# Two hybrid decoder layers: order of gate products, transposes and value products in attention, and the engine that splits the third chunk

### What is the reference?

```python
u = x * (1.0 + sc1) + sh1
proj = u @ w_in                                  # q, k, v of both attentions, gates
y_nsa  = nsa_attention(...)  @ w_bn              # 8 heads: compressed + selected + window branch
y_diff = diff_attention(...) @ w_bd              # 4 heads, each p0 - lam * p1
g_a, g_b = jnp.split(jax.nn.sigmoid(g_m), 2, axis=-1)      # g_m: 2048 columns of proj
mix = (g_a * y_nsa + g_b * y_diff) @ w_o
x = layer_norm(ALPHA * x + (1.0 + g1) * mix, ln1_g, ln1_b)
u = x * (1.0 + sc2) + sh2
x = layer_norm(ALPHA * x + (1.0 + g2) * ((silu(a) * b) @ w_ffn_out), ln2_g, ln2_b)   # a, b = split(u @ w_ffn_in)
```

### Which lines change?

In the attention loop all gate products of a step stand between the masks and the transposes, and the values directly behind the transposes. Behind the normalizations, the low part of the third chunk is written by GpSimd, in the same two halves with the same two signals; VectorE waits for the second half before it goes on to the fourth chunk.

```diff
+            def rest_of(l, name):
+
+                n = split_job(l, name)
+                src = weights_in(pool, l, name)
+                hi, lo = split_slot(l, name)
+                pool.wait_ge(split_hi, n + 1)
+                for half, signal in enumerate((third_half, split_lo)):
+                    part = slice(half * SLOT // 2, (half + 1) * SLOT // 2)
+                    if half:
+                        pool.wait_ge(split_lo, n)
+                    nc.gpsimd.tensor_tensor(lo[:, part], src[:, part], hi[:, part].bitcast(fp32), ALU.subtract)\
+                        .then_inc(signal, 1)
...
             build_flats(0)
-            load_slices(NA, len(ADA_GROUPS) * KD)
+            load_slices(NA, ADA_FFN * KD + NA)
+            rest_of(0, FIRST_SPLIT[0])
+            load_slices(ADA_FFN * KD + NA, len(ADA_GROUPS) * KD)
+            rest_of(1, FIRST_SPLIT[1])
             build_flats(1)
+            rest_of(1, FIRST_SPLIT[0])
...
-                    if m in (1, 2):
-                        prepare_half(l + which, FIRST_SPLIT[which], m - 1)
                     if m:
                         sub_layer_low(n + 1, m - 1)
+                dve.wait_ge(split_lo, split_job(l + which, FIRST_SPLIT[which]) + 1)
                 prepare(l + which, FOURTH_SPLIT[which])
-
-            def prepare_half(l, name, half):
-
-                n, part = split_job(l, name), slice(half * SLOT // 2, (half + 1) * SLOT // 2)
-                src = weights_in(dve, l, name)
-                hi, lo = split_slot(l, name)
-                dve.wait_ge(split_hi, n + 1)
-                V.tensor_tensor(lo[:, part], src[:, part], hi[:, part].bitcast(fp32), ALU.subtract)\
-                    .then_inc((third_half, split_lo)[half], 1)
...
-                    for m, k in units if t == STEPS else units[:1]:
+                    for m, k in units:
                         merge_gate(l, m, k)
                     if 1 <= t <= STEPS:
                         turn(l, t - 1)
-                    for m, k in () if t == STEPS else units[1:]:
-                        merge_gate(l, m, k)
                     if t >= 2:
                         values(l, t - 2)
```

### What did one profiled run look like?

The page is one execution under the profiler, slowest core; times in us unless marked ns, Lnnn a source line. Parts: engine busy times, 40 slices in busy tenths (PEclk is TensorE's granted clock), DMA queues, the critical chain, the costliest instruction groups (busy, mean ns, idle before and its releaser), DMA issues.

```text
span 1624.1 us, 21232 instructions
## 1 busy us (share of the span) xinstructions
PE 1598.3 (98%) x8322; PEld 1266.8 (78%) x8322; DVE 1025.4 (63%) x1624; ACT 625.7 (39%) x1120; POOL 75.8 (5%) x133
## 2 busy tenths in 40 slices
PE   6999999999999999999999999999999999999997
PEld 3878776678878888888878877767887888888886
DVE  4677787869886666667575767776668433333344
ACT  2432454455263332222254335455535432222221
POOL 2400000000000011010010000000000000000000
PEclk9999999999999999999999999999999999999999
DMA  9954222235336666665326322111223333334322
GB/s 308 269 154 130 65 54 65 65 105 159 101 108 204 200 189 188 188 209 172 96 83 182 91 66 53 40 28 49 87 87 90 101 94 104 91 101 123 95 86 76
DMA packets 276818, 193.06 MB, mean 119 GB/s; under 512 B 6808, under 2 KB 263120, under 8 KB 276720
## 3 DMA queue, kind: packets, MB, share of 16 engines
q1 hardware_dynamic: 264112, 147.95, 31.5%
q0 software_dynamic: 12608, 43.77, 9.0%
HBM read 189.59 MB, written 2.10 MB: 118 GB/s over the span
## 4 chain that ended last, share of the span: by engine, by line
PE 93%; DVE 4%; ACT 1%; issue 1%; DMA 1%; SPq 0%; DVEq 0%; ACTq 0%
PE banks L1685 24%; PE banks L1687 23%; PE banks L1686 23%; PE banks L1866 3%; PE banks L1835 3%; PE banks L1894 2%; PE banks L1771 1%; PE banks L1841 1%; PE banks L1773 1%; PE banks L1772 1%; PE banks L1845 1%; PE banks L1900 1%; PE banks L1786 1%; PE banks L1758 1%; PE banks L1754 1%
## 5 line engine op out<-in xcount | busy, mean ns | idle before, releaser
L1685 PE MATMUL banks<-u_hi,w_hi 128*128 128x512 f32 x1112 | 449.9, 405 | 2.2 <-DVE u_lo L1283 2.1
L1037 DVE TENSOR_TENSOR w_lo<-ring,w_hi 128x1024 fp32r<-128x1024 f32 (+3 forms) x239 | 286.8, 1201 | 251.8 <-ACT w_hi L760 250.8
L1687 PE MATMUL banks<-u_hi,w_lo 128*128 128x512 f32 x1112 | 434.0, 390 | 0.0
L1686 PE MATMUL banks<-u_lo,w_hi 128*128 128x512 f32 x1112 | 433.9, 390 | 0.0
L760 ACT ACTIVATE w_hi<-ring 128x1024 fp32r<-128x1024 f32 (+2 forms) x242 | 250.0, 1033 | 155.6 <-PE banks L1687 86.1
L1685 PEld LDWEIGHTS banks<-u_hi,w_hi 128*128 128x128 f32 x1112 | 209.2, 188 | 45.2 <-issue 5.1
L1687 PEld LDWEIGHTS banks<-u_hi,w_lo 128*128 128x128 f32 x1112 | 208.9, 188 | 44.6
L1686 PEld LDWEIGHTS banks<-u_lo,w_hi 128*128 128x128 f32 x1112 | 209.6, 189 | 36.4
L930 ACT ACTIVATE probs<-banks,neg_max 128x128 f32<-128x128 f32 (+3 forms) x192 | 99.0, 524 | 151.4 <-DVE neg_max L1487 151.4
L1686 PE MATMUL banks<-h_lo,w_hi 128*128 128x512 f32 x352 | 137.0, 389 | 0.0
L1687 PE MATMUL banks<-h_hi,w_lo 128*128 128x512 f32 x352 | 137.0, 389 | 0.0
(11 more groups left out here) (274 smaller groups left out, 2233.8 us busy)
## 6 DMA issues: line engine op xcount, KB each, us to landing
ring<-in_w_ffn_in_dram SPq DMA_DIRECT2D x88, 512.0 KB, 3.9
ada_ring<-in_w_ada_dram POOLq DMA_DIRECT2D x80, 512.0 KB, 4.3
ring<-in_w_in_dram SPq DMA_DIRECT2D x72, 512.0 KB, 3.8
ring<-in_w_ffn_out_dram SPq DMA_DIRECT2D x32, 448.0 KB, 3.9
ada_first<-in_w_ada_dram SPq DMA_DIRECT2D x16, 512.0 KB, 7.8
ring<-in_w_out_dram SPq DMA_DIRECT2D x16, 512.0 KB, 4.1
ring<-in_w_ffn_out_dram SPq DMA_DIRECT2D x16, 512.0 KB, 4.2
w<-in_cmp_w_k_dram SPq DMA_DIRECT2D x8, 512.0 KB, 6.3
```

What stands on the lines that cost most here:

```text
L1037: V.tensor_tensor(lo, src, hi.bitcast(fp32), ALU.subtract).then_inc(split_lo, 1)
L1685: M(bank, wh[:, block], sh[:, k, :], start=start, stop=False)
L1686: M(bank, wh[:, block], sl[:, k, :], start=False, stop=False)
L1687: return M(bank, wl[:, block], sh[:, k, :], start=False, stop=stop)
```

### How long did it take before?

| | |
|---|---|
| median of 3 runs | 1626.29 us (1626.04 to 1626.45) |
| profiled execution, its own time | 1625.86 us |
| its span | 1624.1 us |
| mean granted TensorE clock | 0.996 |
| PE busy | 1598.3 us (98%), 8322 matmuls |
| DVE busy | 1025.4 us (63%) |
| ACT busy | 625.7 us (39%) |
| POOL busy | 75.8 us (5%) |
| DVE busy from 262 to 420 us (most of it attention of the first layer) | 121.14 of 158 us |

### What was predicted before the run?

TensorE was taken to set the pace where the change acts, busy in 98% of the span at full clock. 1626.3 - 2.4 - 1.1 = 1622.8 us, with 0.6 us given back: 1623.4 us, range 1619.3 to 1627.3.

### Faster or slower?

New time over old: 1.0041, so close to no change.

| | before | after |
|---|---|---|
| median, runs beside each other | 1626.13 us (5 runs) | 1632.99 us (5 runs) |
| ratio | | 1.0041, 95% interval 1.003 to 1.0052 |
| span of the profiled execution | 1624.1 us | 1631.2 us |
| mean granted TensorE clock | 0.996 | 0.996 |

What follows compares the result with a forecast made beforehand.

Steps and rivals of the forecast that it cites:

- Step 1: Attention, NSA steps: half of the 0.08 to 0.10 us gate-to-value gap goes behind transposes, 48 x 0.05 = 2.4 us saved.
- Step 2: Attention: VectorE gets its transposed block 0.7 to 1.4 us later, but scores await ScalarE's exponentials, which do not need the transposes.
- Step 3: Attention and normalization: VectorE has slack on average; 0.6 us given back for its later copies and contention with GpSimd.
- Step 4: Normalizations: without VectorE's third-chunk half of 0.69 us, a 0.37 us gap before low products closes at three boundaries, 1.1 us saved.
- Step 5: Normalizations: GpSimd needs about 2 us for each half, both with several us before their use.
- The stated way to slower: Attention: VectorE loses 0.7 us in 48 NSA steps, a fifth reaching gate weights or scores, gap whole: about 1632 us; slower 0.11.

### Why was the prediction wrong?

The forecast was 1623.4 us and faster; the kernel took 1632.99 us against 1626.13, 0.41% slower.

**The main cause.** With all gate products of a step in front of them, the transposes come 0.7 us and more later. VectorE issues in a fixed order: scale the probabilities of the last step, take the maxima of this one, copy the transposed block, then scale again. Waiting for the later transposes, it idled 26.3 us instead of 9.2 before its copies in the first attention, and everything behind the copy came later: scaling, the next maxima, ScalarE's exponentials, and so TensorE's next scores but one. TensorE waited 8.2 us in all for exponentials in the trace of the change, 0.3 us before. The new order alone took 1635.08 us against 1626.23, 8.9 us slower. With ScalarE making all the copies and the order still new, it took 1624.43 us against 1626.16. That shows the copy as the way by which the loss came. VectorE having less to do does not explain it: with the old order and the copies of the NSA steps on ScalarE the kernel took 1625.94 us against 1626.23, only 0.3 us less, while the same copies in the new order took off 6.8 us.

The Trainium skill (Perfetto Trace Analysis, Tensor Engine Instruction) calls the instruction queues of ScalarE and VectorE strictly first in, first out. The trace agrees: in step 11 after the change the exponentials were done by about 212.4 us, and the scaling that needs them began only at 213.9 us, because VectorE was at its copy until 212.9 us and then at what the program puts behind it.

**Step 1, a saving of 2.4 us in the passage from full-array gate matmuls to half-array values: wrong.** The forecast halved a gap of 0.08 to 0.10 us when the values stand behind a transpose. Steps without a wait differ by -0.01 us, so the gap stays whole. It is about 0.1 us behind 512-column gate matmuls and behind 128-column transposes alike: 16 value matmuls start 0.97 us after 8 transposes that take 0.11 us each. Only step 2 became shorter, by 0.14 us in each attention, and why it did was not looked into.

**Step 2, the scores wait for exponentials, which do not depend on the transposes: the step that failed.** The program's one semaphore from transposes to exponentials is for the transposes of two steps before, which TensorE issues ahead of the scores in question, so it holds nothing up. But there is a path through VectorE's program order, from the copy of the last block to the maxima that the exponentials need. The numbers to see it by were in the trace of before: scaling 1.4 us, maxima 1.2 us and four exponentials 1.8 us form a loop of 4.4 us and some tenths of semaphore time, and TensorE's step takes 4.7 to 5.4 us in the stretch where the loss is largest (steps 8 to 13). The copy of 0.7 us fits only while the exponentials run, and there only if its transposes are done by then.

**Step 3, VectorE has slack on average, and 0.6 us are enough for its later copies and for GpSimd together: mis-sized.** It cost 8.9 us. Three quarters busy holds for the attention (144.25 us of the 190 from 160 to 350 us; of the stretch from 262 to 420 us that it was read from, the attention fills only half), but this average says nothing of a loop that is nearly as long as the step. The loss sits in ten steps of each attention, 0.2 to 1.1 us each, and most others lose nothing.

**Step 4, the third chunk's half off VectorE closes a gap of 0.37 us at three boundaries, 1.1 us: right in mechanism, sized too small.** The gap closed (0.60 us from start to start became 0.22). The trace has 0.6 us at each boundary, as two groups of three low products also took about 0.1 us less each until the next product (0.79 and 0.80 us before, 0.70 and 0.68 after, behind the first normalization). The weight loads of both had waited for VectorE's `u_lo` before, 0.27 and 0.63 us, which the forecast left out. Alone this half of the change gained 2.1 us, 1624.05 against 1626.16.

**Step 5, GpSimd needs about 2 us for each half: too high.** It took 1.28 us for 512 elements, 0.69 us by VectorE. The row it was taken from, 1.0 us for 248 elements, is of a strided, broadcast addition, and a rate does not carry over from it. Nothing hung on this, as GpSimd was done with both halves before TensorE started on the chunk (at 462.3 us against 463.3 behind the first normalization). The Trainium skill (GPSIMD Engine Reference, Elementwise — side-by-side cycle accounting) puts a two-input f32 operation at 1.96 times VectorE's time for 2048 elements; here it is 1.86 for 512.

**The stated way to slower** was this mechanism, VectorE waiting for late transposes and a fraction of that reaching the scores, at about 1632 us. The outcome was this one, and it had been given 11%. That its number came within 1 us is in part luck: it counted a fifth of 0.7 us in each of 48 steps, 6.7 us lost, and the 1.1 us gained at the normalizations; each alone, the halves measured 8.9 us lost, most of it in ten steps of each attention, and 2.1 us gained, and the two errors partly cancel. What was missing was to walk the loop through one step with the transposes moved back, which the trace of before allowed.

### What carries over to other kernels?

On an engine with a fixed order, a wait moves everything behind it. Before you make a producer later, list what stands behind its consumer in that order and see whether that list leads back to the engine that sets the pace. Compare the length of such a loop with the step, not the busy share with one. When work must come late, give its consumer to an engine that has already done its part of the loop: here ScalarE copies behind its exponentials, and the same late transposes cost nothing.

### What did the runs show of the hardware?

On TensorE, half-array work (values as 128x64, scores as 64x128) started 0.32 to 0.33 us behind the last matmul of a full-array gate product, full-array transposes only 0.23 us. A gate product with half-array values in front of it and half-array scores behind it took 0.89 us, where three such matmuls in a row cost 0.69. Moving the values in front of the remaining gate products brought about that neighbourhood in most NSA steps and, with the waits for exponentials as before (0.3 us), made the kernel 7.5 us slower (1633.74 against 1626.23).

Changing to such values cost about 0.1 us from 128-column transposes as from 512-column gate matmuls. GpSimd took 1.28 us for an f32 subtraction of 128x512 elements, VectorE 0.69 us.
